# Scans with their two halves solved in turn, another order of the work around the levels, and the experts' first rows copied first

### Which function is being tuned?

```python
def wkv_scan(s0, r, w, k, v, kk, a, reverse):
    def step(s, inp):
        r_t, w_t, k_t, v_t, kk_t, a_t = inp
        sa = jnp.einsum('bhij,bhj->bhi', s, -kk_t)
        s = s * w_t[:, :, None, :] + sa[..., None] * (kk_t * a_t)[:, :, None, :] + v_t[..., None] * k_t[:, :, None, :]
        return s, jnp.einsum('bhij,bhj->bhi', s, r_t)
    ...
    s_fin, o = lax.scan(step, s0.astype(jnp.float32), xs, reverse=reverse)

def moe(h, P, l):
    ...
    hid = jax.nn.silu(jnp.einsum('nd,edf->nef', hf, P['exp_gate'][l])) * jnp.einsum('nd,edf->nef', hf, P['exp_up'][l])
    routed = jnp.einsum('nef,efd->nd', hid * combine[..., None], P['exp_down'][l])
    ...
```

### What does the change do?

The solve takes the first half of the chunk first (`solve_half(n, 0)`), carries its result over to the second half's right side (`carry`, and one addition on VectorE) and then takes the second (`solve_half(n, 1)`); the off-diagonal block of the inverse is no longer formed. `results` is split in two and `states` stands behind level 1. On VectorE the two `invert` of a level stand together, with the sums of decays, the masks and the scalings behind or between levels. On ScalarE decays, rates, exponentials, key rates and the copies of the turned keys move by one place or more. At the experts ScalarE copies the first rows before it asks for further weights, and VectorE blanks one of the rooms.

```diff
 # ScalarE
-                    if more:
-                        decays(n + 1)
-                    if n:
-                        solved(n - 1)
+                    if n:
+                        solved(n - 1, 0)      # between the copies to GB and to BF
...
+                    if n:
+                        solved(n - 1, 1)
                     for lv in range(1, LEVELS):
-                        if lv == 4:
-                            ... copies to BTM, KTM
                         for g in range(2):
                             ... copy to YS
-                        if more and lv == 1:
-                            rates(n + 1)
+                            if more and lv == 3 and g == 0:
+                                rates(n + 1)
+                        if more and lv == 1:
+                            decays(n + 1)
                         if more and lv == 3:
                             exponentials(n + 1)
+                        if more and lv == 4:
                             key_rates(n + 1)
+                        if lv == LEVELS - 1:
+                            ... copies to BTM, KTM
...
+                turned(0)
                 eng.wait_ge(more_ready, 1)
                 eng.wait_ge(blank, 2)
                 further(0)
-                eng.wait_ge(blank, X_RING + ROOMS - 1)
-                further(2)
-                eng.wait_ge(blank, X_RING + ROOMS)
+                eng.wait_ge(room_blank, 1)
                 further(1)
-                turned(0)
...
+                    if i == 0:
+                        eng.wait_ge(blank, X_RING + ROOMS - 1)
+                        further(2)
 # VectorE
                 def cross_blocks(n):
-                    ... copy to ZS, then -1 times into XU
+                    eng.wait_ge(cross_filled, n + 1)
+                    do(eng.tensor_tensor(RSB[S, :], RSB[S, :], ps[S, 4, :], ALU.add), cross_ready)
...
                     invert(n, 1, 0)
-                    if more:
-                        sum_decays(n + 1, 0)
-                        sum_decays(n + 1, 1)
                     invert(n, 1, 1)
                     if n:
                         leave_scan(n - 1)
                     if more:
-                        sum_decays(n + 1, 2)
-                        sum_decays(n + 1, 3)
+                        for j in range(QT):
+                            sum_decays(n + 1, j)
                     mask_grams(n, 0)
                     invert(n, 2, 0)
                     if more:
                         centre_decays(n + 1)
-                    mask_grams(n, 1)
                     invert(n, 2, 1)
                     ...
+                    mask_grams(n, 1)
+                    invert(n, 3, 0)
+                    invert(n, 3, 1)
                     mask_grams(n, 2)
-                    invert(n, 3, 0)
                     mask_grams(n, 3)
-                    invert(n, 3, 1)
                     invert(n, 4, 0)
                     invert(n, 4, 1)
                     scale_removal, scale_queries, scale_updates   # were around the two
...
+                do(eng.memset(more_w[1], 0.0), room_blank)        # was GpSimd's
 # TensorE
+                def solve_half(n, part):
+                    ...
+                    for u in range(8):
+                        o = slice(u * HD, (u + 1) * HD)
+                        mm = matmul(ps[r, 3, o], XX2[n % 2][r, x, u, :], RSB[r, o], start=True, stop=True)
+                    mm.then_inc(u_filled, 1)
+                def carry(n):
+                    ...
+                    for u in range(8):
+                        o = slice(u * HD, (u + 1) * HD)
+                        mm = matmul(ps[S, 4, o], BF[F, u, :], USB[F, o], start=True, stop=True)
+                    mm.then_inc(cross_filled, 1)
...
                     block_grams(n)
-                    cross_y(n - 1)
+                    solve_half(n - 1, 0)
                     decay_or_rate(n + 1, 0)
-                    cross_x(n - 1)
+                    carry(n - 1)
                     level_y(n, 0, 0), level_y(n, 0, 1)
-                    solve(n - 1)
-                    decay_or_rate(n + 1, 1)
+                    solve_half(n - 1, 1)
                     level_y(n, 1, 0), level_y(n, 1, 1)
-                    results(n - 1)
+                    results(n - 1, (0, 1))
                     level_x(n, 1, 0), level_x(n, 1, 1)
+                    results(n - 1, (2, 3)), states(n - 1)
                     level_y(n, 2, 0)
+                    decay_or_rate(n + 1, 1)
                     level_y(n, 2, 1), pair_grams(n, 0), level_x(n, 2, 0)
-                    pair_grams(n, 1)
                     level_x(n, 2, 1), level_y(n, 3, 0)
+                    pair_grams(n, 1)
                     level_y(n, 3, 1)
-                    pair_grams(n, 2)
                     level_x(n, 3, 0)
-                    pair_grams(n, 3)
                     level_x(n, 3, 1)
+                    pair_grams(n, 2)
                     level_y(n, 4, 0), level_y(n, 4, 1)
-                    turn_keys(n)
+                    pair_grams(n, 3)
                     level_x(n, 4, 0), level_x(n, 4, 1)
+                    turn_keys(n)
```

More of the change, by code:

```diff
@@ L234, in program @@
         YS = at(B1, 2, 4 * HALF_P); B1 += 512
-        ZS = YS.rearrange("p g n -> p (g n)").rearrange("p (u t) -> p u t", u=8)
         GB = at(B1, 8, HALF_P); B1 += 512
         BF = at(B1, 8, HALF_P); B1 += 512
-        XU = at(B1, 8, HALF_P); B1 += 512
         RSB = at(B1, 512); B1 += 512
@@ L355, in program @@
         queries_ready, gb_filled, gb_ready = lsem("queries_ready"), lsem("gb_filled"), lsem("gb_ready")
-        cross_filled, cross_ready, side_ready = lsem("cross_filled"), lsem("cross_ready"), lsem("side_ready")
+        cross_filled, cross_ready = lsem("cross_filled"), lsem("cross_ready")
         state_written = lsem("state_written")
@@ L372, in program @@
         list_ready, more_ready = lsem("list_ready"), lsem("more_ready")
-        blank = lsem("blank")
+        blank, room_blank = lsem("blank"), lsem("room_blank")
         more_landed = [lsem(f"more{i}_landed") for i in range(ROOMS)]
@@ L552, in _ @@
                                                  con[:, None, m:m + HALF_P].to_broadcast([P, 4, HALF_P]), ALU.mult), block_ready)
-                    _, S = first_half(n)
-                    eng.wait_ge(inv_ready, 2 * LEVELS * (n + 1))
-                    if n:
-                        eng.wait_ge(u_filled, n)
-                    do(eng.tensor_copy(XU[S, :, :], XX2[n % 2][S, 1 - d, :, :]), side_ready)
                 for t in range(NT):
@@ L583, in _ @@
                 gather(X_RING)
-                do(eng.memset(more_w[1], 0.0), blank)
                 eng.wait_ge(list_ready, 2)
@@ L753, in _, with solved @@
                 mod_rows(MOD_B + 5, 2)
-                def solved(n):
-                    eng.wait_ge(u_filled, n + 1)
-                    do(eng.activation(USB, ps[:, 3, :], ACT.Copy, scale=-1.0), u_ready)
+                def solved(n, part):
+                    r = first_half(n)[part]
+                    eng.wait_ge(u_filled, 2 * n + part + 1)
+                    do(eng.activation(USB[r, :], ps[r, 3, :], ACT.Copy, scale=-1.0), u_ready)
                 for n, (d, c) in enumerate(SCANS):
                     more = n + 1 < len(SCANS)
-                    _, S = first_half(n)
+                    F, _ = first_half(n)
                     eng.wait_ge(gb_filled, n + 1)
@@ L764, in _ @@
                         do(eng.activation(by_half(GB, h), ps[:, b, 0:4 * HALF_P].rearrange("p (j t) -> p j t", j=QT), ACT.Copy), gb_ready)
+                    if n:
+                        solved(n - 1, 0)
                     for h, b in enumerate((0, 6)):
-                        do(eng.activation(by_half(BF[S, :, :], h), ps[S, b, 4 * HALF_P:8 * HALF_P].rearrange("p (j t) -> p j t", j=QT),
+                        do(eng.activation(by_half(BF[F, :, :], h), ps[F, b, 4 * HALF_P:8 * HALF_P].rearrange("p (j t) -> p j t", j=QT),
                                           ACT.Copy), gb_ready)
-                    if more:
-                        decays(n + 1)
                     if n:
-                        solved(n - 1)
+                        solved(n - 1, 1)
                     for lv in range(1, LEVELS):
-                        if lv == 4:
+                        for g in range(2):
+                            eng.wait_ge(y_filled, 2 * LEVELS * n + 2 * lv + g + 1)
+                            do(eng.activation(YS[:, g, :], ps[:, (0, 6)[g], 0:4 * HALF_P], ACT.Copy), y_ready)
+                            if more and lv == 3 and g == 0:
+                                rates(n + 1)
+                        if more and lv == 1:
+                            decays(n + 1)
+                        if more and lv == 3:
+                            exponentials(n + 1)
+                        if more and lv == 4:
+                            key_rates(n + 1)
+                        if lv == LEVELS - 1:
```

(75 more changed lines are left out.)

### What does the profiler show before the change?

How to read it: one execution, slowest core, us unless ns; L and a number is a source line. 1 busy time by engine, 2 the same in 40 slices (tenths; PEclk the granted TensorE clock), 3 DMA queues, 4 the chain that set the end, 5 groups by cost and what they waited for, 6 DMA issues and landing times.

```text
span 2515.5 us, 49912 instructions
## 1 busy us (share of the span) xinstructions
PE 2214.6 (88%) x20674; PEld 1656.4 (66%) x20674; DVE 1125.5 (45%) x1893; ACT 714.3 (28%) x1268; POOL 350.4 (14%) x389
## 2 busy tenths in 40 slices
PE   5999978878997889999779997888799888999996
PEld 3995567666886755555479755767588785554544
DVE  2456655645333522222363676555453354222224
ACT  3323444323222211221133245443222231221211
POOL 0000022210000222322100001222000003232320
PEclk7998898898998899999889989989899989999998
DMA  7334600001325298989652354000032344998986
GB/s 300 118 114 155 249 3 7 2 2 51 126 101 219 87 376 327 349 333 354 243 208 101 129 186 166 3 7 3 3 115 84 148 179 170 346 362 311 352 308 268
DMA packets 69272, 437.97 MB, mean 174 GB/s; under 512 B 23857, under 2 KB 26801, under 8 KB 37425
## 3 DMA queue, kind: packets, MB, share of 16 engines
q1 hardware_dynamic: 37504, 381.94, 39.1%
q0 software_dynamic: 28800, 37.83, 4.5%
q10 hardware_dynamic: 2736, 14.94, 1.4%
HBM read 546.03 MB, written 57.93 MB: 240 GB/s over the span
## 4 chain that ended last, share of the span: by engine, by line
PE 63%; DMA 14%; DVE 13%; issue 4%; ACT 3%; POOL 1%; SPq 0%; ACTq 0%; DVEq 0%; POOLq 0%
PE ps L1465 45%; DMA y_rows<-arena,mat 11%; PE ps L2066 8%; PE ps L2089 5%; PE ps L2053 2%; DVE W_lo L450 1%; DMA arena<-y_rows 1%; DMA h_room<-weights 1%; DVE arena L1239 1%; DVE arena L1138 1%; DVE arena L1152 1%; ACT W_hi L444 1%; DMA branches<-weights 1%; DVE arena L1059 1%; PE ps L1601 1%
## 5 line engine op out<-in xcount | busy, mean ns | idle before, releaser
L1465 PE MATMUL ps<-arena 64*64 64x64 f32 (+5 forms) x8704 | 428.3, 256 | 103.7 <-POOL arena L551 23.5
L1465 PEld LDWEIGHTS ps<-arena 64*64 64x64 f32 (+3 forms) x8704 | 355.8, 157 | 168.1 <-issue 57.6
L1465 PE MATMUL ps<-H_hi,W_lo 128*128 128x384 f32 x768 | 266.5, 347 | 30.5 <-DVE H_lo L948 24.7
L2066 PE MATMUL ps<-arena 128*64 128x256 f32 x1408 | 271.6, 394 | 21.4 <-ACT arena L860 17.0
L1465 PE MATMUL ps<-H_hi,W_hi 128*128 128x384 f32 x768 | 261.4, 340 | 0.0
L1465 PE MATMUL ps<-H_lo,W_hi 128*128 128x384 f32 x768 | 261.4, 340 | 0.0
L444 ACT ACTIVATE W_hi<-slot 128x3072 fp32r<-128x3072 f32 x44 | 122.0, 2772 | 378.5 <-DMA slot<-weights 170.5
L2066 PEld LDWEIGHTS ps<-arena 128*64 128x64 f32 x1408 | 156.9, 141 | 101.1 <-ACT arena L860 19.3
L551 POOL TENSOR_TENSOR arena<-arena,con 128x256 f32<-128x256 f32 x144 | 107.0, 743 | 758.1 <-ACT arena L764 515.1
L450 DVE TENSOR_TENSOR W_lo<-slot,W_hi 128x3072 fp32r<-128x3072 f32 x44 | 147.8, 3358 | 143.4 <-ACT W_hi L444 143.1
L1370 DVE COPY arena<-ps 128x512 f32<-128x512 f32 x100 | 69.2, 692 | 270.3 <-DMA y_rows<-arena,mat 210.6
(11 more groups left out here) (284 smaller groups left out, 3706.6 us busy)
## 6 DMA issues: line engine op xcount, KB each, us to landing
slot<-weights SPq DMA_DIRECT2D x130, 1536.0 KB, 7.1
arena<-weights SPq DMA_DIRECT2D x92, 1536.0 KB, 10.1
h_room<-weights ACTq DMA_DIRECT2D x48, 1536.0 KB
branches<-weights ACTq DMA_DIRECT2D x24, 1536.0 KB
arena<-y_rows SPq DMA_DIRECT2D x8, 1536.0 KB, 18.1
slot<-y_rows SPq DMA_DIRECT2D x4, 1536.0 KB, 8.1
mat<-params SPq DMA_DIRECT2D x3, 1664.0 KB, 12.4
h_room<-weights SPq DMA_DIRECT2D x2, 1536.0 KB, 26.4
```

The lines of the kernel that those rows point to most:

```text
L1465: mm = eng.matmul(*args, **kw)
L2066: mm = eng.matmul(ps[o, 2 + i % 2, 0:256], XT[:, i % 2, k, o], w[h][0][:, k * 256:(k + 1) * 256], start=(k == 0), stop=(k == KD - 1))
```

### How fast was the old version?

| | us |
|---|---|
| median of 3 runs | 2506.48 |
| lowest, highest run | 2499.78, 2509.34 |
| profiled execution, its own time | 2517.51 |
| span of the profiled execution | 2515.5 |
| busy TensorE (PE) | 2214.6 (88%) |
| busy VectorE (DVE) | 1125.5 (45%) |
| busy ScalarE (ACT) | 714.3 (28%) |
| busy GpSimd (POOL) | 350.4 (14%) |

### Did it help?

Faster: a run takes 3.4% less time than it did.

| | before | after |
|---|---|---|
| median, us | 2507.91 | 2424.84 |
| lowest to highest, us (4 runs each) | 2499.78 to 2519.62 | 2419.57 to 2429.99 |
| after / before | | 0.9656, 95% interval 0.9616 to 0.9696 |
| profiled execution, its own time | 2517.51 | 2419.57 |

The change makes the kernel faster by 83 us, 3.4%.

What follows compares the result with a forecast made beforehand. TensorE was taken to set the pace, in order, standing still for steps on other engines. From 2506 us, 32 us for the scans and 14 us for the experts were subtracted, giving 2460 us, between 2425 and 2490.

Steps and rivals of the forecast that it cites:

- the term of the scans: Six scans a layer: three quarters of 21.6 us of TensorE waits go, 16 us a layer, 32 us in two.
- four waits of TensorE: First layer's scans: ScalarE's copy 9.4 us, VectorE's masking 7.1, GpSimd's level mask 6.9, VectorE's state update 5.1; 28.5 us together.
- the three that were counted: Scans: waits on ScalarE's copy, VectorE's masking and state update, 21.6 us a layer, three quarters counted as gone.
- The fourth: Scans: TensorE's 6.9 us wait on GpSimd's level mask, not counted as gone because GpSimd's masks stay where they were.
- The masks' earlier notice and the sums of decays: Scans: masks get a level's notice before the next Gram blocks; two sums leave level 1's gap; part of 32 us.
- The halves solved in turn: Scans: eight small products and GpSimd's copy drop, a ScalarE copy joins the chain; counted as nothing.
- The experts' term: First expert pair: idle time before the first product goes; 7 us a layer counted, 14 us in two.
- The way to the slower side: Level 3: TensorE waits for ScalarE's rates; about 38 us return, about 2512 us; slower given 0.06.

### Why was the prediction wrong in size?

The time came out 0.2 us below the predicted range of 2425 to 2490 us, at 2424.84 us (likeliest case: 2460 us). Faster was right; the sum, 46 us of gain where 83 us came, was not.

**The main cause of the gain** is that the turned keys no longer stand between level 4's first products and their copies. With the keys and their two copies put back there alone, all else as changed, the kernel took 2482.6 us: about 58 of the 83 us come back. Before, in the fifth scan of the second layer:

```profile
1728.84 0.38 ACT L779 ACTIVATE arena<-ps 128x256 f32<-128x256 f32 x1 [0.91 <-PE ps L1465]
...
1734.64 1.09 PE L1728 MATMUL ps<-con,arena 128*128 128x128 f32 x8
...
1735.83 0.60 ACT L775 ACTIVATE arena<-ps 128x512 f32<-128x512 f32 x1 [1.00 <-PE ps L1728]
1736.46 0.60 ACT L776 ACTIVATE arena<-ps 128x512 f32<-128x512 f32 x1
1737.09 0.80 ACT L779 ACTIVATE arena<-ps 128x256 f32<-128x256 f32 x2
1737.53 1.16 PE L1465 MATMUL ps<-arena 64*64 64x64 f32 x64 [1.79 <-ACT arena L779]
```

TensorE turned the keys (1.09 us) and ScalarE copied them (twice 0.60 us) while level 4's products lay ready, and TensorE's next step waited for all of it. After the change the keys fill a time in which TensorE would have waited for VectorE. From level 3's second copy (1728.84 here) to level 4's first (1737.09) the first five scans of the two layers needed, in ten scans together:

| kernel | us in ten scans | one scan |
|---|---|---|
| before | 83.2 | 8.1 to 9.7 |
| after, with keys and masks put back | 85.4 | 8.1 to 9.7 |
| after, with the keys alone put back | 81.2 | 8.0 to 9.1 |
| after | 40.8 | 3.9 to 4.7 |

So 42 of the 83 us lie between these two copies, and with the keys put back nearly all of it is there again. The keys are not alone in it: of the 8.25 us before, the keys and their copies hold up level 4's copies for some 2.4 us (from the turning at 1734.64 to 1737.09), and with the keys put back in the new order the turning waits besides for the last mask (1.32 us). How the 42 us divide between the keys and the new places of Gram blocks and masks is open, since the keys were not moved alone in the kernel before.

**The step that failed is the term of the scans**, 32 us, read from four waits of TensorE (28.5 us in a layer) of which three quarters of three were counted. The size of those waits was read about rightly, though the stretch read began 20 us into the first scan: over all scans of the first layer the three that were counted, ScalarE's copy, VectorE's masking and its state update, fell by 15 us (24.1 to 9.4 us), and 16 us were counted. The fourth was read wrongly. The waits on GpSimd's level mask, left at their size because GpSimd's masks stay where they were, fell from 9.4 to 1.0 us. They were not GpSimd's, as one of the nine in the first layer shows:

```profile
357.48 0.88 DVE L1059 TENSOR_TENSOR_SCAN arena<-con,arena 128x128 f32<-128x128 f32 x2
358.38 0.73 POOL L551 TENSOR_TENSOR arena<-arena,con 128x256 f32<-128x256 f32 x1 [3.98 <-PE ps L1465]
358.40 0.69 DVE L1152 TENSOR_TENSOR arena<-arena,ps 128x512 f32<-128x512 f32 x1
...
359.19 0.68 PE L1465 MATMUL ps<-arena 64*64 64x64 f32 x16 [0.96 <-POOL arena L551]
```

By the code the mask at 358.38 is for the level after; the product at 359.19 needs VectorE's subtraction (line 1152), which stands behind two sums of decays. GpSimd's mask only ended at the same time. All nine waits end 0.10 us after such a subtraction, five of them with the sums just ahead of it and four with a mask of the Gram blocks: the work that the change moved.

Above all, the scans lost 82 us in both layers, and only 43 us of that are idle time of TensorE (107.8 to 64.4 us); the other 38 us are busy time (449.2 to 411.1 us), which the prediction took for fixed. It is not fixed, for two reasons. Work that the chain has to pass, such as the 1.09 us of turning, is busy time and yet part of the delay. And TensorE's granted clock falls to half behind its waits: in the first five scans of the two layers the means of the windows come to 99 us at 1.2 GHz before and 32 us after (each window's length times twice what its clock lacks to 1). The price of that shows in one execution of the kernel with only the halves changed, where the same fifth scan took 46.6 us at a mean clock of 0.81 in one layer and 42.3 us at 1.00 in the other. That is 0.24 us for a microsecond at half clock, and two like scans after the change (38.5 us at 0.86, 35.7 us at 0.95) give 0.39 us; by these, 67 us less at half clock are some 16 to 26 us of the gain, an estimate. It is a rough one, since the clock differs between executions too: an execution of the kernel with only the experts changed, whose scans are those of before, came to 85 us at 1.2 GHz. That the waits bring the clock down was tried by itself: with 6.5 us of products that nobody reads put into the waits of each of eight scans of the old kernel, the clock was 1.00 in all eight, and the time stayed (2510.1 against 2507.8 us) though some 52 us of work were added.

The Trainium skill's page "TensorE: Matmul & The Clock Gate" ("A second HAM failure mode: psum-queue depth-cycling") says of another kernel that TensorE, idling briefly between groups of products, goes back and forth between the two clocks and pays for each return. The trace agrees for a scan with the keys put back: 1.00 up to level 4's copies, with single waits of 1.32 and 1.79 us around them, and 0.73 behind.

**The masks' earlier notice and the sums of decays**, to which the prediction gave most of the three waits, gave nothing that could be measured where they were tried. With masks and keys put back together the kernel took 2475.0 us, no more than with the keys alone; in the profiles the new place of the masks, beside the old place of the keys, shortens the first five scans of the two layers by 9 us (387.7 to 379.0 us) and lengthens the two last scans by 18 us (131.5 to 149.1 us). Why the last scans suffer was not tried, nor the masks beside the new place of the keys. With two sums put back alone the kernel took 2415.5 us, against 2424.8 us, at overlapping intervals. The prediction was right that the sums held TensorE up before (0.96 us in the rows above), but the change put all four of them in the way of level 2's subtraction, where TensorE now waits up to 2.17 us.

**The halves solved in turn** were counted as nothing. Alone they gave 15 us (2493.3 us, ratio 0.9938, 0.9906 to 0.9969). The likely reason, not taken apart, is that the ScalarE copy that joined the chain costs less than what left it: the eight products, the GpSimd copy and the second VectorE step.

**The experts' term**, 14 us, came to nothing. With that part alone the kernel took 2507.9 us, ratio 0.9988 (0.9957 to 1.0018). The prediction named the reason, that the next pair may wait for its extra weights, and still counted 7 us a layer. The load is issued 1.4 us after VectorE's copy of the first rows, as before, and the second pair's product starts 12.4 us after the issue, behind a wait of 8.20 us for the load. Before, that product started 14.9 us after the issue (874.13 to 889.03), so about 2.5 us a layer was all there was to win. The row that would have shown it, the issue of the second pair's weights at 874.13, was in the timeline of before.

**The way to the slower side**, ScalarE's rates between the two copies of level 3, was not taken: the four activations take 1.57 us there, and TensorE works through them without a stop (6.73 us in one piece). The change did make one new wait in the scans, but behind the sums of decays.

The parts need not add up: keys 58 us, halves 15 us and experts nothing leave 10 us for the rest of the order, which was not run by itself and is less than the intervals can resolve.

### What carries over to other kernels?

In a chain that passes from engine to engine, look for side work that stands between a result and the copy that the chain waits for, and count all of it, its own busy time on the bounding engine too; move it to where that engine would wait anyway. When a profile names the releaser of a wait, check by the code that the waiter needs just that instruction: another engine may have ended at the same time. A wait of TensorE is priced with the clock behind it: compare the same instructions at the two clocks before the busy time is called fixed. A start that comes sooner is worth only what the next start allows, so read the second step's release as well as the first's.

### What did the runs show of the hardware that was not expected?

Work added to TensorE can cost nothing: 6.5 us of products in each of eight scans that had 6 to 9 us of idle time changed the kernel's time by 0.14% (interval -0.23% to 0.5%), while TensorE's other products ran at 1.00 of the clock instead of 0.81 to 0.92. No single wait of TensorE in the old scans was over 1.8 us, and the clock fell behind them all the same. Where it falls varies within one execution: the same scan of one kernel, with the same instructions, took 42.3 us in one layer and 46.6 us in the other.
